# A timetable made for pairs: the score products of two ticks together, in the mixer stage of a decoder block on 8 cores

## The edit

S of an odd tick moves one tick earlier in the list, next to S of the even tick ahead of it. Ahead, the list reads S(t+1), fills, V(t), S(t+2), fills, V(t+1); now it is S(2m), S(2m+1), fills, V(2m-1), fills, V(2m), S(2m+2), S(2m+3), and so on. E and V keep their times, and the number of banks and of SBUF tiles stays. The numbers of `TABLE`, all twelve entries, are replaced by others; of these one entry's first lines are shown.

```diff
 TABLE = [
...
-    {("vi", 0, 1): -31.56, ("vi", 0, 0): -29.82, ("vi_d", 0, 1): -30.9, ("vi_d", 0, 0): -28.82, ("k", 0): -27.329,
-     ("k_d", 0): -27.34, ("g",): -25.56, ("vi", 1, 1): -23.73, ("g_d",): -25.69, ("vi_d", 1, 1): -23.2, ("f", 0): -23.69,
-     ("f", 1): -21.31, ("lg",): -3.65, ("f_d", 0): -22.58, ("f_d", 1): -22.579, ("s1",): -19.81, ("q",): -20.14, ("s2",): -19.54,
...
+    {("vi", 0, 1): -31.42, ("vi", 0, 0): -29.48, ("vi_d", 0, 1): -29.24, ("vi_d", 0, 0): -27.62, ("k", 0): -27.34,
+     ("k_d", 0): -25.47, ("g",): -23.49, ("vi", 1, 1): -26.05, ("g_d",): -23.08, ("vi_d", 1, 1): -24.6, ("f", 0): -22.63,
+     ("f", 1): -23.38, ("lg",): -22.28, ("f_d", 0): -22.54, ("f_d", 1): -22.539, ("s1",): -19.43, ("q",): -19.79,
...
@@ timetable()
     for t, (n, s) in enumerate(STEPS):
-        at["S", t], at["E", t], at["V", t] = t - 1 + 0.002, t + 0.152, t + 0.752
+        at["S", t], at["E", t], at["V", t] = t - 1 - t % 2 + 0.002, t + 0.152, t + 0.752
         if s == 8 * (n % 4) + 3:
             at["C", n] = t + 1 + 0.1
```

More of the change, by code:

```diff
@@ L41 @@
 TABLE = [
[5 rows of a table removed]
[L47 to L54, removed]
[5 rows of a table removed]
-     ("sum",): -2.49, ("kf",): -18.81, ("tails",): 2.31, ("qr_d",): 3.13, ("mids",): 2.54, ("kd",): -14.77, ("tail_e",): 3.59,
-     ("gb",): 4.11, ("e_neg",): 3.17, ("e_pos",): 3.16, ("T",): 6.64, ("ktl",): 3.71, ("turn",): 6.53, ("turn_d",): 5.37,
[3 rows of a table removed]
-     ("ho",): 22.18, ("ho_d",): 22.28, ("o",): 23.56, ("o_d",): 27.03, ("square",): 28.59, ("ot",): 27.11, ("ot_d",): 27.35,
-     ("ss",): 31.28, ("ss_d",): 33.29, ("comb",): 36.82, ("mixed",): 27.38, ("gain",): 43, ("eu",): 37.45},
[5 rows of a table removed]
-     ("turn",): 27.111, ("turn_d",): 32.51, ("sum",): 27.32, ("wq",): 30.78, ("mids",): 27.61, ("tails",): 31.35, ("kf",): 9.38,
-     ("e_neg",): 36, ("e_pos",): 37.05, ("ktl",): 35.83, ("qt",): 37.8, ("tail_e",): 29.94, ("qe",): 43.37, ("ends",): 35.28,
[3 rows of a table removed]
-     ("square",): 46.76, ("ho_d",): 46.24, ("ss_d",): 47.79, ("ss",): 47.54, ("comb",): 51.08, ("ot",): 51.36, ("eu",): 53.38,
-     ("ot_d",): 51.31, ("gain",): 52.67, ("mixed",): 39.25},
@@ L79 @@
-    {("vi", 0, 0): 24.73, ("vi_d", 0, 0): 26.49, ("gate",): 28.03, ("gz",): 31.8, ("ge",): 32.54, ("gs",): 32.71,
-     ("k", 0): 30.59, ("cum",): 34.09, ("k_d", 0): 32.69, ("q",): 32.06, ("q_d",): 33.51, ("k", 1): 35.75, ("k_d", 1): 34.96,
[3 rows of a table removed]
[L84 to L92, removed]
[5 rows of a table removed]
-     ("tail_e",): -13.98, ("hp",): -12.73, ("e_neg",): -13.21, ("k_d", 1): -13.34, ("kd",): -14.47, ("e_pos",): -6.86,
-     ("ktl",): -10, ("T",): -11.94, ("ends",): -10.26, ("hp_d",): -10.5, ("T_d",): -10.43, ("st", 0): -10.13, ("st_o", 0): -9.73,
-     ("qt",): -7.87, ("st", 1): -9.89, ("st_o", 1): -8.41, ("st_d", 0): -8.52, ("sb", 0): -6.39, ("st_d", 1): -8.48,
-     ("sb", 1): -8.53, ("sc",): -6.05, ("sc_d",): -6.03, ("qe",): -5.93, ("st", 2): 2.12, ("load_p",): -8.38, ("st_o", 2): 2.94,
-     ("st_d", 2): 2.86, ("sb", 2): -1.55, ("ho",): 3.81, ("ho_d",): 3.82, ("o",): 4.16, ("o_d",): 5.7, ("square",): 7.97,
-     ("ss_d",): 14.3, ("ot",): 12.13, ("ot_d",): 14.83, ("ss",): 13.48, ("comb",): 17.8, ("eu",): 18.64, ("mixed",): 13.56,
-     ("gain",): 19.85},
@@ L105 @@
-    {("k", 0): -14.75, ("k_d", 0): -14.19, ("vi", 0, 0): -11.66, ("vi_d", 0, 0): -10.14, ("f", 0): -7.869, ("f_d", 0): -7.46,
-     ("vi", 0, 1): -6.88, ("vi_d", 0, 1): -6.53, ("vi", 1, 1): -4.76, ("q",): -3.79, ("qr",): -1.43, ("vi_d", 1, 1): -3.62,
-     ("q_d",): -2.51, ("qr_d",): -1.62, ("g",): 0.2, ("f", 1): 2.57, ("g_d",): 0.92, ("f_d", 1): 1.84, ("s1",): 4.68,
-     ("k", 1): 3.21, ("s2",): 4.77, ("k_d", 1): 4.66, ("vi", 1, 0): 4.06, ("s3",): 5.54, ("vi_d", 1, 0): 4.661, ("s4",): 5.76,
-     ("sum",): 5.79, ("mids",): 10.44, ("tails",): 11.17, ("lg",): 19.24, ("ends",): 14.53, ("kf",): 6.85, ("e_neg",): 10.38,
-     ("e_pos",): 10.74, ("ktl",): 16.77, ("kd",): 8.76, ("tail_e",): 12.4, ("qt",): 11.64, ("T",): 15.19, ("T_d",): 15.59,
-     ("st", 0): 15.88, ("sc",): 16.85, ("qe",): 20.5, ("st_o", 0): 17.75, ("sc_d",): 18.46, ("st_d", 0): 18.69, ("sb", 0): 20.17,
-     ("st", 1): 18.51, ("st_o", 1): 20.16, ("st_d", 1): 20.42, ("sb", 1): 17.6, ("st", 2): 20.3, ("st_o", 2): 21.82,
-     ("st_d", 2): 21.73, ("sb", 2): 19.81, ("ho",): 23.6, ("ho_d",): 22.48, ("o",): 24.7, ("o_d",): 24.85, ("square",): 26.7,
-     ("ss",): 26.56, ("ss_d",): 27.45, ("comb",): 27.65, ("eu",): 29.55, ("ot",): 34.57, ("ot_d",): 36.12, ("gain",): 36.14,
-     ("mixed",): 25.34},
@@ L116 @@
-    {("k", 0): 6.59, ("vi", 0, 1): 9.45, ("k_d", 0): 8.88, ("vi_d", 0, 1): 12.94, ("vi", 0, 0): 7.95, ("q",): 11.11,
-     ("vi_d", 0, 0): 10.14, ("q_d",): 13.24, ("vi", 1, 1): 13.74, ("vi_d", 1, 1): 15.74, ("f", 0): 15.73, ("f_d", 0): 17.99,
-     ("vi", 1, 0): 17.991, ("vi_d", 1, 0): 18.93, ("f", 1): 19.19, ("f_d", 1): 19.95, ("s1",): 21.56, ("g",): 22.22,
-     ("s2",): 23.14, ("g_d",): 22.24, ("k", 1): 24.24, ("s3",): 23.19, ("k_d", 1): 24.36, ("qr",): 26.48, ("s4",): 25.57,
-     ("sum",): 24.88, ("lg",): 35.35, ("qr_d",): 24.92, ("kf",): 20.74, ("tails",): 25, ("tail_e",): 28.67, ("e_neg",): 29.58,
-     ("mids",): 26.39, ("e_pos",): 30.1, ("T",): 29.47, ("kd",): 24.69, ("qt",): 31.31, ("qe",): 30.47, ("ktl",): 30.24,
-     ("T_d",): 30.38, ("ends",): 32.24, ("st", 0): 32.241, ("sc",): 32.81, ("st_o", 0): 33.61, ("sc_d",): 32.26,
-     ("st_d", 0): 32.6, ("sb", 0): 29.45, ("st", 1): 35.8, ("st_o", 1): 36.21, ("st_d", 1): 36.28, ("sb", 1): 41.35,
-     ("st", 2): 41.66, ("st_o", 2): 42.54, ("st_d", 2): 40.41, ("sb", 2): 40.82, ("ho",): 43.08, ("ho_d",): 43.55, ("o",): 44.25,
-     ("o_d",): 44.36, ("square",): 46.22, ("ss",): 47.38, ("ss_d",): 47.75, ("comb",): 49.79, ("ot",): 51.64, ("ot_d",): 51.31,
-     ("mixed",): 55.19, ("gain",): 51.95, ("eu",): 51.68},
[4 rows of a table removed]
-     ("q_d",): 39.53, ("tail_e",): 41.8, ("e_neg",): 45, ("mids",): 39.07, ("ends",): 39.65, ("kd",): 36.4, ("e_pos",): 42.66,
[4 rows of a table removed]
-     ("hs",): 60.32, ("o_d",): 58.74, ("hs_o",): 60.96, ("hs_d",): 59.87, ("hx",): 63.02, ("hv",): 63.72, ("square",): 60.38,
-     ("ss",): 65.07, ("ss_d",): 65.38, ("hv_d",): 62.92, ("ht",): 67.08, ("ht_d",): 69.08, ("comb",): 65.37, ("eu",): 75.7,
-     ("gain",): 76.71, ("ot",): 80.65, ("mixed",): 71.56, ("ot_d",): 81},
[5 rows of a table removed]
-     ("tail_e",): -13.47, ("hp",): -13.31, ("e_neg",): -11.92, ("k_d", 1): -11.29, ("kd",): -16.29, ("e_pos",): -4.57,
-     ("ktl",): -9.75, ("T",): -11.84, ("ends",): -9.03, ("hp_d",): -11.06, ("T_d",): -10.99, ("st", 0): -11.19,
-     ("st_o", 0): -9.06, ("qt",): -4.45, ("st", 1): -6.52, ("st_o", 1): -5.54, ("st_d", 0): -8.92, ("sb", 0): -10.15,
-     ("st_d", 1): -6.21, ("sb", 1): -6.32, ("sc",): -3.68, ("sc_d",): -3.85, ("qe",): -0.07, ("st", 2): 2.3, ("st_o", 2): 2.89,
-     ("st_d", 2): 3.75, ("sb", 2): 4.58, ("ho",): 5.23, ("ho_d",): 6.6, ("o",): 4.54, ("o_d",): 4.66, ("square",): 8.21,
-     ("ss_d",): 15.13, ("ot",): 11.84, ("ot_d",): 13.1, ("ss",): 13.46, ("comb",): 16.27, ("eu",): 17.26, ("mixed",): 19.61,
-     ("gain",): 19.31},
@@ L151 @@
-    {("k", 0): -14.36, ("k_d", 0): -11.71, ("vi", 0, 0): -11.46, ("vi_d", 0, 0): -9.52, ("f", 0): -9.29, ("f_d", 0): -9.44,
-     ("vi", 0, 1): -5.53, ("vi_d", 0, 1): -5.58, ("vi", 1, 1): -7.46, ("q",): -3.39, ("qr",): -1.85, ("vi_d", 1, 1): -7.49,
-     ("q_d",): -2.23, ("qr_d",): 0, ("g",): 0.001, ("f", 1): 0.49, ("g_d",): 0.651, ("f_d", 1): 0.95, ("s1",): 3.2,
-     ("k", 1): 2.67, ("s2",): 5.82, ("k_d", 1): 2.98, ("vi", 1, 0): 6.68, ("s3",): 8, ("vi_d", 1, 0): 6.87, ("s4",): 8.06,
-     ("sum",): 10.2, ("mids",): 12.38, ("tails",): 10.82, ("lg",): 20.14, ("ends",): 12.5, ("kf",): 6.73, ("e_neg",): 12.72,
-     ("e_pos",): 13.62, ("ktl",): 16.76, ("kd",): 8.68, ("tail_e",): 11.78, ("qt",): 15.22, ("T",): 15.14, ("T_d",): 15.39,
-     ("st", 0): 16.74, ("sc",): 16.78, ("qe",): 16.96, ("st_o", 0): 17.3, ("sc_d",): 18.3, ("st_d", 0): 19.08, ("sb", 0): 19.73,
-     ("st", 1): 18.91, ("st_o", 1): 19.91, ("st_d", 1): 21.24, ("sb", 1): 9.56, ("st", 2): 20.8, ("st_o", 2): 21.241,
-     ("st_d", 2): 21.72, ("sb", 2): 23.4, ("ho",): 23.67, ("ho_d",): 23.79, ("o",): 24.69, ("o_d",): 25.62, ("square",): 25.95,
-     ("ss",): 25.63, ("ss_d",): 26.5, ("comb",): 33.21, ("eu",): 35.69, ("ot",): 35.02, ("ot_d",): 35.08, ("gain",): 34.73,
-     ("mixed",): 25.92},
@@ L162 @@
-    {("k", 0): 8.29, ("vi", 0, 1): 7.79, ("k_d", 0): 11.35, ("vi_d", 0, 1): 9.38, ("vi", 0, 0): 12.39, ("q",): 10.24,
-     ("vi_d", 0, 0): 13.461, ("q_d",): 12.23, ("vi", 1, 1): 13.45, ("vi_d", 1, 1): 13.8, ("f", 0): 15.53, ("f_d", 0): 17.28,
-     ("vi", 1, 0): 18.6, ("vi_d", 1, 0): 19.5, ("f", 1): 20.72, ("f_d", 1): 21.28, ("s1",): 21.281, ("g",): 22.36,
-     ("s2",): 23.02, ("g_d",): 23.57, ("k", 1): 24.55, ("s3",): 24.14, ("k_d", 1): 24.53, ("qr",): 25.57, ("s4",): 24.94,
```

(104 more changed lines are left out.)

## What the kernel has to compute

```python
SEQ = 4096; Q_BLOCK = 128; FOX_HEADS = 8; FOX_HEAD_DIM = 64
HGRN_HEADS = 4; HGRN_KDIM = HGRN_VDIM = 128; HGRN_CHUNK = 64

def block(args):                                  # forgetting attention
    q_blk, c_blk, idx = args
    logits = jnp.einsum('bhqd,bhkd->bhqk', q_blk, k).astype(jnp.float32) * scale
    logits = logits + c_blk[..., :, None] - c[:, :, None, :]
    ...
    logits = jnp.where(causal, logits, -jnp.inf)
    p = jax.nn.softmax(logits, axis=-1)
    return jnp.einsum('bhqk,bhkd->bhqd', p.astype(v.dtype), v)

def step(state, inp):                             # HGRN2, one chunk
    qc, kc, vc, lfc = inp
    cum = jnp.cumsum(lfc, axis=-2)
    ...
    o_intra = jnp.einsum('bhts,bhsv->bhtv', scores, vc)
    o_inter = jnp.einsum('bhtd,bhdv->bhtv', qc * jnp.exp(cum), state)
    ...
    return new_state, o_intra + o_inter

def _hybrid_mixer(x, w_in, b_fox_f, lb, norm_g, w_out):
    proj = jnp.einsum('bsd,dc->bsc', x, w_in)
    ...                                           # both head groups
    mixed = jnp.concatenate([fox_o, hgrn_o], axis=-1)
    return jnp.einsum('bsc,cd->bsd', mixed, w_out)
```

## The kernel as it stood

| what | before |
|---|---|
| time, median of 3 (lowest to highest) | 1460.73 us (1458.98 to 1462.63) |
| the profiled execution: time, span of the slowest core | 1460.42 us, 1458.9 us |
| spans of the eight cores | 1440.7 to 1458.9 us |
| mean granted TensorE clock of the cores | 0.966 to 0.979 |
| TensorE busy | 1359.0 us (93%) |
| ScalarE busy | 926.4 us (63%) |
| VectorE busy | 898.1 us (62%) |
| GpSimd busy | 327.1 us (22%) |

### Profiler output for the unedited kernel

How to read it: one execution, slowest core, us unless ns; L and a number is a source line. 1 busy time by engine, 2 the same in 40 slices (tenths; PEclk the granted TensorE clock), 3 DMA queues, 4 the chain that set the end, 5 groups by cost and what they waited for, 6 DMA issues and landing times.

```text
span 1458.9 us, 34290 instructions; the slowest of 8 cores (1440.7 to 1458.9 us)
## 1 busy us (share of the span) xinstructions
PE 1359.0 (93%) x10837; PEld 773.7 (53%) x10837; DVE 898.1 (62%) x1771; ACT 926.4 (63%) x1601; POOL 327.1 (22%) x365
## 2 busy tenths in 40 slices
PE   2899999999999999999599699999999999989997
PEld 1566656656665666655255354445555555544443
DVE  1665565566556746752477154997888888844444
ACT  0268876898879988999277135787666666631111
...
GB/s 147 46 101 60 59 47 72 110 38 53 60 110 31 88 60 56 34 47 15 146 159 117 101 30 16 87 131 88 51 63 53 61 59 52 65 52 87 116 115 101
DMA packets 29819, 108.75 MB, mean 75 GB/s; under 512 B 3560, under 2 KB 3944, under 8 KB 24400
## 3 DMA queue, kind: packets, MB, share of 16 engines
...
HBM read 159.37 MB, written 16.78 MB: 121 GB/s over the span
## 4 chain that ended last, share of the span: by engine, by line
PE 43%; ACT 2%; DMA 2%; issue 2%; DVE 2%; ACTq 0%; POOLq 0%; POOL 0%; DVEq 0%
PE ps L1593 21%; PE ps L1525 15%; PE ps L1548 4%; DMA at_WU<-wslab 2%; PE ps L1577 1%; ACT at_junk L1650 1%; PE ps L1559 1%; DVE at_y L1779 1%; ACT at_xb L1662 1%; PE ps L1535 0%; PE ps L1570 0%; PE ps L1509 0%; PE ps L1505 0%; ACT at_XT L1669 0%; DVE at_st L1783 0%
## 5 line engine op out<-in xcount | busy, mean ns | idle before, releaser
L907 ACT ACTIVATE sb_PT<-ps,sb_Bk 128x512 bf16<-128x512 f32 (+3 forms) x640 | 374.3, 662 | 68.5 <-PE ps L624 58.0
L1593 PE MATMUL ps<-at_XT,at_WU 128*128 128x413 bf16 (+1 forms) x1760 | 309.1, 338 | 0.9 <-DVE at_TA L1847 0.9
L1593 PEld LDWEIGHTS ps<-at_XT,at_WU 128*128 128x128 bf16 x1760 | 171.5, 98 | 137.4 <-issue 1.3
L1494 POOL TENSOR_TENSOR at_H<-at_TG,at_TA 128x411 bf16<-128x411 f32 (+1 forms) x110 | 116.4, 1058 | 252.7 <-ACT at_TG L1739 252.6
L1847 DVE SCALAR_TENSOR_TENSOR at_TG<-ps,sb_pp,at_TG 128x411 f32<-128x411 f32 (+1 forms) x220 | 140.8, 640 | 51.4 <-ACT at_TG L1731 51.4
L1525 PE MATMUL ps<-at_WD,at_H 128*128 128x512 bf16 x704 | 155.1, 384 | 4.7 <-POOL at_H L1494 4.7
L710 PE MATMUL ps<-sb_WA,at_xb 128*128 128x256 bf16 x1024 | 124.6, 276 | 21.0 <-DMA sb_WA<-winA 18.5
L1847 DVE SCALAR_TENSOR_TENSOR at_TA<-ps,sb_pp,at_TA 128x411 f32<-128x411 f32 (+1 forms) x220 | 139.8, 635 | 5.3 <-ACT at_TA L1731 5.3
L651 PE MATMUL ps<-sb_V,sb_PT 128*128 128x65 bf16 x2368 | 136.1, 198 | 7.2 <-ACT sb_PT L907 4.2
L651 PEld LDWEIGHTS ps<-sb_V,sb_PT 128*128 128x128 bf16 x2368 | 107.5, 100 | 54.9 <-issue 30.8
L624 PE MATMUL ps<-sb_QT,sb_KT 64*128 64x512 bf16 (+3 forms) x640 | 126.1, 384 | 0.8
...
## 6 DMA issues: line engine op xcount, KB each, us to landing
at_xb<-xP POOLq DMA_DIRECT2D x32, 1024.0 KB, 10.5
...
sb_WB<-winB POOLq DMA_DIRECT2D x4, 1024.0 KB, 18.9
```

What stands on the lines that cost most here:

```text
L907: e.activation(out=PT[no % NPT][:, 0:512 - off], in_=ps[sring.of.get((t, x), 0)][:, 0:512 - off], func=AF.Exp, scale=0.125, bias=Bk[j][:, ...
L1494: e.tensor_tensor(out=H[:, i, 411 * j:411 * j + m], in0=TG[k][:, 0:m], in1=TA[k][:, 0:m], op=ALU.mult).then_inc(*gated(i, j))
L1593: mm = e.matmul(ps[k][:, 0:w], WU[n % 4][:, c, :], XT[:, c, 411 * j:411 * j + w], start=(c == 0), stop=(c == NCH - 1))
```

## A guess before measuring

The prediction took TensorE to set the mixer's pace, as long as ScalarE keeps up. At most 16 us won, less 3 to 5 us lost to ScalarE, left 7 to 12, about 10: 1451 us, range 1438 to 1467.

## Measured

Run time went down by 1.3%.

| what | before | changed |
|---|---|---|
| undisturbed executions | 1457.54 to 1462.63 us | 1441.49 and 1442.47 us |
| median of all executions | 1459.86 us (4) | 1525.12 us (4) |
| spans of the eight cores, profiled execution | 1440.7 to 1458.9 us | 1424.3 to 1440.0 us |
| ratio | | 0.9874, 95% interval 0.9855 to 0.9893 |

The change makes the kernel faster by 1.26%, about 18 us.

The account below looks back on a forecast made before the run.

Parts of the forecast that it names:

- TensorE sets the pace, and fewer visits to half height save time: Middle of the mixer: TensorE busy 98 to 99 us of every 100, so time off its stream comes off the end.
- A visit to the score products costs 0.10 us beyond its work, a weight load that nothing hides: TensorE's score products: a visit lasts 0.32 us, 0.216 us of it work, about 0.10 us an uncovered weight load.
- 160 pairs of ticks lose a visit: Score products in the mixer: one uncovered load vanishes per pair, 160 times 0.10 us, 16 us at most.
- Scores that need their banks a tick earlier tie TensorE tighter to ScalarE, which costs 3 to 5 us: Odd ticks' scores wait for banks that exponentials must empty, two ticks after these could start, not nearly three; loses 3 to 5 us.
- The strongest way to the slower side: Fills delay odd exponentials; TensorE stalls 0.15 us in each of 160 pairs, costing 24 us: 1469 us; slower given 0.19.

## Looking back

### Why the prediction was right or wrong

The main cause of the measured gain, 1459.9 to 1442 us: TensorE loses about 0.10 us at every change between full-height products (128 rows) and half-height products (64 rows, the scores above all), both on the way in and on the way out, and with the scores of two ticks in one visit the changed kernel makes 244 such round trips instead of 342. When the two visits of a pair were parted again by the value products between them, and all else stayed as in the changed kernel, the kernel took 1456.8 us; as ratios to the kernel before, 0.9993 instead of 0.9874, which is 17 us given back, with the same TensorE idle time of 24.0 us between the first and the last score product. The gain comes only with a table of fills made for it: the pairs with the old table took 1513.2 us, the new table without the pairs 1482.8 us, both slower than the 1459.9 us of before.

**TensorE sets the pace, and fewer visits to half height save time: right.** The changed kernel took 1441.5 to 1442.5 us, inside the range of 1438 to 1467 but at its lower end; the forecast was 1451 us, with about 10 us won, and 18 were.

**A visit to the score products costs 0.10 us beyond its work, a weight load that nothing hides: this is the step that failed, by half.** The forecast read the price from the way out alone. There it holds: from the first score product to the next full-height product, two visits of 0.32 us became one of 0.53 us. But the way in costs as much. Before, these value products stood ahead of score products that start at 504.94:

```profile
504.60 0.41 PE L651 MATMUL ps<-sb_V,sb_PT 128*128 128x65 bf16 x8
```

They take 0.34 us until the scores start. With a full-height product behind them, eight such take 0.24 us. From start to start, the medians over the trace are 29 ns from one value product to the next, 127 ns from a value product to a score product, in the kernel before and the changed one alike. Where score products were made full-height with zeros, the 127 ns became 33 ns, and the time from the first of two score products to the next full-height product became 0.44 us, twice 0.216 with nothing on top. So a round trip costs 0.10 us in and 0.10 us out, and the cause is the change of height; whether the 0.10 us is the weight load or the array running empty, these runs don't separate. The Trainium skill has a rule for such changes, in TensorEngine Tiling (Array Packing), Key Properties: "Changing tiling mode (not just tile) drains the TensorE". This case's trace agrees, with 0.10 us for each change.

**160 pairs of ticks lose a visit: too many.** In the 64 ticks on the diagonal, products for the mask that are not half-height follow a tick's scores, so their 32 pairs don't join; 128 do. And of half-height products that used to stand next to scores (the sums of the HGRN2 states), some now need a visit of their own: half-height visits without a score product number 24 before and 53 after. Counted over the starts in the trace, TensorE goes from half height back to full height 342 times before and 244 times after. That is 98 x 0.20 = 20 us, where the forecast had 160 x 0.10 = 16 us at most. That 16 was so near 20 is luck: the price was half of the true one and the number of visits over half as large again.

**Scores that need their banks a tick earlier tie TensorE tighter to ScalarE, which costs 3 to 5 us: right in kind, and about in size.** TensorE waits 3.5 us at score products for exponentials, where it had no such wait. All its idle time within the ticks grew by 6.7 us (17.3 to 24.0); what the rest waits for was not added up. 20 less 6.7 is 13 us, beside 14.9 us measured between the first and the last score product. The cores ran a little more at the full clock (mean 0.975, before 0.972); at most 5 us could come from that, since it makes about 10 us less at half clock, and I have not separated it.

**The strongest way to the slower side, ScalarE's fills that hold up the odd tick's exponentials and stall TensorE at the second score product for 24 us: it does not happen, but only because of the new table.** The forecast gave the table no part in this. With the old table exactly this stall came, 36.7 us of it, and the kernel was 54 us slower than before: fills of ScalarE stood between the exponentials of the two ticks, while the next pair's second scores waited for their bank. Moving the exponentials of both ticks together, still with the old table, took the wait down to 6.5 us and the time down by 33 us.

**What the forecast left out: the ticks start earlier.** The first score product starts at 76.9 us instead of 80.3 on the mean of the eight cores, 3.4 us that no term of the forecast had. With the old table and the pairs it was at 80.3 us, with the new table and no pairs at 76.9, so this comes with the table; that it is the order of the fills ahead of the first tick is argued, not shown. Beside the 10 us forecast, the 18 us measured hold about 4 us more from the visits (20 instead of 16) and these 3.4 us.
